# The sum of squares of a feed-forward's norm: one TensorE total behind GpSimd's additions in place of one total per tile

## What was changed

Where the squared tiles are added.

ScalarE writes the square of tile 0 into `ffn_mean` and the other seven into the two buffers as before. GpSimd adds tiles 1 to 7 into `ffn_mean`: 1 to 4 before the front half of the third slab is split, 5 to 7 between its front and its back half. TensorE no longer makes totals in `first_tiles`; it makes one total of `ffn_mean` behind the second of the eight feature steps of the next gate tile.

```diff
+            def squares_added(ks):
+
+                base_n, base_added = PRE["ffn_pre"][1], PRE["ffn_pre"][1] - PRE_ORDER.index("ffn_pre")
+                for k in ks:
+                    pool.wait_ge(n_sq, base_n + k + 1)
+                    if k >= 2:
+                        pool.wait_ge(n_added, base_added + k - 1)
+                    nc.gpsimd.tensor_tensor(ffn_mean[:], ffn_mean[:], tmp[k % 2][:], ALU.add).then_inc(n_added, 1)
...
                 split_next(first + 1)
-                split_front_first(first + 2)
+                if name == "ffn":
+                    squares_added(range(1, 5))
+                split_front_first(first + 2, range(5, KT) if name == "ffn" else ())
                 split_next(first + 3)
...
                 for k in range(tiles):
-                    if totals and k:
-                        total_tile(name, k - 1, 3)
-                    if totals and k == tiles - 1:
-                        total_tile(name, k, 3)
                     pe.wait_ge(n_lo, before + k + 1)
...
+            def ffn_total():
+
+                pe.wait_ge(n_added, PRE["ffn_pre"][1] - PRE_ORDER.index("ffn_pre") + KT - 1)
+                over_features(wide(3), ffn_mean, ones[:]).then_inc(n_sum, 1)
...
-                    tile(0, 0, normed, KT, 2 * (j % 2), late=late).then_inc(w_used, 1)
+                    tile(0, 0, normed, KT, 2 * (j % 2), between=ffn_total if first == j else None, late=late).then_inc(w_used, 1)
...
-                square_tile("ffn_pre", k, x[:, k, :], (x_added, KT + k + 1))
+                square_tile("ffn_pre", k, x[:, k, :], (x_added, KT + k + 1), ffn_mean[:])
```

More of the change, by code:

```diff
@@ L587, in split_slabs, with split_front_first @@
                         split(s, 2 * pr + s + 1)
-            def split_front_first(n):
+            def split_front_first(n, behind_front=()):
                 s, front, back = n % 2, slice(0, HALF), slice(HALF, 1024)
@@ L597, in split_front_first @@
                                         ALU.subtract).then_inc(front_split, 1)
+                squares_added(behind_front)
                 pool.wait_ge(w_used, n - 1)
@@ L860, in kept_busy, with first_tiles @@
                     nc.tensor.matmul(ps[:, 2, 0:P], ident[:], ones[:], start=True, stop=True)
-            def first_tiles(slabs, name, src, busy=22, totals=False):
+            def first_tiles(slabs, name, src, busy=22):
                 tiles, before = PRE[name]
@@ L1250, in _ @@
             pe.wait_ge(y_free, 2 + 2 * KT)
-            first_tiles("ffn", "ffn_pre", normed, 40, True)
+            first_tiles("ffn", "ffn_pre", normed, 40)
             ffn_chunk(0, CHUNK, 1)
@@ L1556, in squares, with square_tile @@
                     nc.scalar.activation(tmp[k % 2][:], src(k), ACT.Square).then_inc(n_sq, 1)
-            def square_tile(name, k, src, ready):
+            def square_tile(name, k, src, ready, first=None):
                 before = PRE[name][1]
@@ L1562, in square_tile @@
                 if k >= 2:
-                    act.wait_ge(n_added, before - PRE_ORDER.index(name) + k - 1)
-                nc.scalar.activation(tmp[k % 2][:], src, ACT.Square).then_inc(n_sq, 1)
+                    act.wait_ge(n_added, before - PRE_ORDER.index(name) + k - (1 if first is None else 2))
+                nc.scalar.activation(tmp[k % 2][:] if k or first is None else first, src, ACT.Square).then_inc(n_sq, 1)
             def post_square(post, k, src):
```

## The program it belongs to

```python
def _rmsnorm(x, g):
    xf = x.astype(jnp.float32)
    y = xf * lax.rsqrt(jnp.mean(xf * xf, axis=-1, keepdims=True) + EPS)
    return (y * g.astype(jnp.float32)).astype(x.dtype)
...
def _swiglu(h, w_gate_up, w_down):
    g, u = jnp.split(h @ w_gate_up, 2, axis=-1)
    return (jax.nn.silu(g) * u) @ w_down
...
    h = _rmsnorm(x, norm_ffn_pre)
    x = x + _rmsnorm(_swiglu(h, w_gate_up, w_down), norm_ffn_post)
```

## Where the time went without the edit

| what | value |
|---|---|
| time, median of 3 runs | 3223.78 us (3219.6 to 3226.76) |
| span of the profiled execution | 3225.5 us |
| TensorE matmul busy | 3076.3 us (95%) |
| VectorE busy | 1733.0 us (54%) |
| ScalarE busy | 1056.4 us (33%) |
| GpSimd busy | 1376.3 us (43%) |

### Its profile

How to read it: one execution, slowest core, us unless ns; L and a number is a source line. 1 busy time by engine, 2 the same in 40 slices (tenths; PEclk the granted TensorE clock), 3 DMA queues, 4 the chain that set the end, 5 groups by cost and what they waited for, 6 DMA issues and landing times.

```text
span 3225.5 us, 37565 instructions
## 1 busy us (share of the span) xinstructions
PE 3076.3 (95%) x13415; PEld 2409.8 (75%) x13426; DVE 1733.0 (54%) x2569; ACT 1056.4 (33%) x1639; POOL 1376.3 (43%) x799
## 2 busy tenths in 40 slices
PE   8999998999998999999999799989999999999998
PEld 6788785668876788888888576758666778877886
DVE  3799965545344522222222731245795676666648
ACT  3321315620334300000000333145676367762221
POOL 3254333334441233434334143265000467777878
PEclk9899999999999999999999899999999999999999
DMA  2022310025110011111111113352431257779774
GB/s 107 27 87 96 141 56 14 1 92 191 62 60 14 33 51 48 46 52 46 52 46 46 42 52 119 108 172 76 114 89 66 98 197 261 261 286 388 248 251 173
DMA packets 118695, 351.96 MB, mean 109 GB/s; under 512 B 12844, under 2 KB 24276, under 8 KB 117816
## 3 DMA queue, kind: packets, MB, share of 16 engines
q1 hardware_dynamic: 92224, 277.65, 25.3%
q10 hardware_dynamic: 26360, 72.84, 6.1%
HBM read 246.61 MB, written 103.57 MB: 109 GB/s over the span
## 4 chain that ended last, share of the span: by engine, by line
PE 72%; DVE 8%; POOL 7%; issue 7%; ACT 4%; DMA 2%; SPq 0%; POOLq 0%; ACTq 0%; DVEq 0%
PE ps L836 20%; PE ps L838 20%; PE ps L837 20%; POOL left_lo L715 4%; PE ps L886 3%; POOL part_in L710 2%; PE ps L1058 2%; PE ps L1396 1%; PE ps L1384 1%; PE ps L1048 1%; DMA x_kept_scratch<-x 1%; PE ps L1369 1%; PE ps L1370 1%; PE ps L860 1%; DMA part_in<-mlp_weights_dram 1%
## 5 line engine op out<-in xcount | busy, mean ns | idle before, releaser
L573 POOL TENSOR_TENSOR w_hi<-w_raw,zero 128x1024 fp32r<-128x1024 f32 x133 | 254.2, 1911 | 943.4 <-PE ps L838 936.9
L836 PE MATMUL ps<-normed_hi,w_hi 128*128 128x512 f32 x976 | 387.0, 396 | 3.4 <-DVE normed_lo L2259 2.3
L838 PE MATMUL ps<-normed_hi,w_lo 128*128 128x512 f32 x976 | 380.0, 389 | 0.0
L837 PE MATMUL ps<-normed_lo,w_hi 128*128 128x512 f32 x976 | 379.8, 389 | 0.0
L715 POOL TENSOR_TENSOR left_lo<-part_in,left_hi 128x512 fp32r<-128x512 f32 x208 | 286.0, 1387 | 140.9 <-ACT left_hi L2065 94.5
L576 POOL TENSOR_TENSOR w_lo<-w_raw,w_hi 128x1024 fp32r<-128x1024 f32 x133 | 338.2, 2543 | 10.4
L836 PEld LDWEIGHTS ps<-normed_hi,w_hi 128*128 128x128 f32 x976 | 183.2, 188 | 46.0 <-issue 8.2
L837 PEld LDWEIGHTS ps<-normed_lo,w_hi 128*128 128x128 f32 x976 | 183.2, 188 | 41.3 <-issue 3.8
L838 PEld LDWEIGHTS ps<-normed_hi,w_lo 128*128 128x128 f32 x976 | 183.2, 188 | 38.5
L836 PE MATMUL ps<-h_hi,w_hi 128*128 128x512 f32 x528 | 207.3, 393 | 1.4 <-ACT wi_t L1610 1.4
L837 PE MATMUL ps<-h_lo,w_hi 128*128 128x512 f32 x528 | 206.2, 390 | 0.0
(11 more groups left out here) (488 smaller groups left out, 7583.1 us busy)
## 6 DMA issues: line engine op xcount, KB each, us to landing
w_raw<-weights_dram SPq DMA_DIRECT2D x164, 512.0 KB, 3.2
part_in<-mlp_weights_dram SPq DMA_DIRECT2D x144, 256.0 KB, 4.6
mlp_parts_scratch<-part_t SPq DMA_DIRECT2D x64, 512.0 KB, 4.7
down_t<-mlp_parts_scratch SPq DMA_DIRECT2D x64, 512.0 KB, 6.4
mlp_parts_scratch<-part_b SPq DMA_DIRECT2D x32, 512.0 KB, 5.0
down_b<-mlp_parts_scratch SPq DMA_DIRECT2D x32, 512.0 KB, 6.8
gates_scratch<-tmp ACTq DMA_DIRECT2D x24, 512.0 KB, 2.6
gated<-gates_scratch ACTq DMA_DIRECT2D x24, 512.0 KB, 5.4
```

What stands on the lines that cost most here:

```text
L573: nc.gpsimd.tensor_tensor(w_hi[s][:], raw[s][:], zero[:, 0:1].broadcast_to([P, 1024]), ALU.add).then_inc(w_rounded, 1)
L836: nc.tensor.matmul(out, sh, mh, start=start, stop=False)
L837: nc.tensor.matmul(out, sh, ml, start=False, stop=False)
L838: return nc.tensor.matmul(out, sl, mh, start=False, stop=stop)
```

## On the chip

About level: a run takes 0.19% more time than it did.

| what | value |
|---|---|
| kernel before, timed beside it | 3227.23 us, median of 10 runs (3219.6 to 3230.02) |
| after the change | 3231.3 us, median of 10 runs (3226.15 to 3236.1) |
| ratio after / before | 1.0019, 95% interval 1.0011 to 1.0026 |
| span of the profiled execution | 3234.3 us |

What follows compares the result with a forecast made beforehand. TensorE's chain bounded the stretch before; after the change VectorE's normed_lo, held by GpSimd, would. The last step ends 5.8 us later, the single total adds 1.72 us: 7.5 us slower, 3231.3 us, range 3223.5 to 3239.

Steps and rivals of the forecast that it cites:

- The sign and the size: Whole kernel: 7.5 us slower, 3231.3 us; chances: slower by over 0.2% 0.58, within 0.2% 0.36, faster 0.06.
- The hold: Norm before the first feed-forward: six whole-tile GpSimd additions delay VectorE's last normed_lo by some 6 x 2.4 = 14.4 us.
- Taking the totals off TensorE: Same norm: eight totals, 13.75 us, leave TensorE's chain; 6.8 us saved if GpSimd does not hold VectorE.
- one step of 2.77 us: End of that norm: TensorE's last 12-matmul step, 2.77 us, follows VectorE's last normed_lo.
- a wait of 1.38 us on ScalarE: Before VectorE's last normed_lo: the 1.38 us wait for ScalarE, itself held by the totals, disappears.
- The single total: Next gate tile: one total adds 1.72 us; the seventh addition is done before it is due.
- The rival: Same norm: GpSimd's additions slip in without holding VectorE, 6.8 us saved, 3217.0 us; faster by over 0.2% had 0.06.

## Review

### Why the prediction was right, and where its terms were off

**The main cause.** The change is slower, by 6.1 us as the ratio of the times has it, because six of GpSimd's seven whole-tile additions hold up VectorE, which feeds TensorE in this stage: it makes normed_lo, without which the step of a tile can't start. Such an addition takes GpSimd 2.43 us (the fifth 3.35), and VectorE's addition to x that meets it takes 3.30 us in place of 1.22. Two runs show it from both sides. The stage is measured from VectorE's first operation of this norm to the end of the next gate tile; it took 53.46 us before and 63.79 us after the change. With the additions narrowed to 8 columns, and all else of the change in place, the stage was 4.93 us shorter than before the change and the kernel took 3218.14 us against 3222.74 us for the kernel before (ratio 0.9983, 0.9972 to 0.9993). With the whole additions put beside the unchanged totals of the kernel before, the stage was 8.66 us longer and the kernel took 3235.41 us (ratio 1.0039, 1.0027 to 1.0052). The Trainium skill, page "SBUF — State Buffer", section "SBUF: two separate sides", says of the port pair that VectorE and GpSimd share that it is "an **exclusive lock**, not a bandwidth split", held for the whole instruction. The trace agrees: of the 1.22 us that VectorE's addition takes alone, 1.08 us lay behind the end of GpSimd's 2.43 us one, and with half the columns, 1.33 us on GpSimd, the wait shrank by the 1.10 us by which GpSimd's instruction was shorter.

**The sign and the size.** 7.5 us slower was forecast, 3231.3 us; the median after the change was 3231.3 us, and the ratio of 1.0019 (1.0011 to 1.0026) is 6.1 us, 3.5 to 8.4. The absolute time agrees to the tenth by luck, since the kernel before was 3223.78 us when the forecast was made and 3227.23 us beside the change. The chance of 0.58 stood on slower by over 0.2%; the ratio lies just inside the band of 0.2%, which had 0.36, and its interval reaches over the edge. The size is luck in part as well: with the clock held at 2.4 GHz the stage was 7.50 us longer than before, the sum that was forecast, but two errors nearly cancel in it. The hold on VectorE was taken 1.9 us too large, and about 1.5 us of a second step were left out; both follow below.

**Taking the totals off TensorE: right, and worth what VectorE leaves.** The forecast took eight totals, 13.75 us, off TensorE's chain, but counted at most 6.8 us as saved, since VectorE's last normed_lo then ends last. With the additions narrowed to 8 columns 4.93 us were saved. The forecast had one step of 2.77 us left behind the last normed_lo. There were nearly two, 4.3 us in that run, because the last two normed_lo come one behind the other, 1.2 us apart, and a step takes 2.7 us.

**The hold: right in kind, a little too large.** The forecast had six additions hold VectorE for their whole length, 6 x 2.4 = 14.4 us, less a wait of 1.38 us on ScalarE that falls away: 13.0 us. Measured, the last normed_lo ended 43.63 us into the stage against 32.49 before, 11.1 us later. An addition costs VectorE 2.08 us and not 2.4: GpSimd had begun 0.21 us before VectorE came, and VectorE's addition ended 0.14 us sooner behind GpSimd's end than its 1.22 us alone would have it. Five times 2.08 us make 10.4 us. The fifth addition followed on GpSimd's split of half a slab; that turn cost VectorE 2.13 us more than the split alone had before the change. Together this is 12.5 us, less the 1.38 us.

**What was left out: the clock.** TensorE's gaps, 1.1 to 3.5 us ahead of steps 1 to 6 (of 0 to 7), were not priced. In the profiled execution the granted clock was at 1.2 GHz from 1101.5 to about 1107.8 us, just when TensorE had become the chain again, and the last two steps took 8.44 us (1101.54 to 1109.98). With ten idle products in each gap the clock stayed at 2.4 GHz, and the stage took 60.96 us in place of 63.79: 2.83 us less. The profiled stage adds up so: the last normed_lo came 11.1 us later; from its end to the end of the steps it took 7.18 us and not 9.76 as before, with the totals between, which is 2.6 us less; the single total took 1.72 us. That makes 10.3 us, more than the 6.1 us by the ratio, and the run with idle products was not measurably quicker in time (1.0025, 1.0015 to 1.0035), so how often the clock falls there is open. The Trainium skill, page "TensorE: Matmul & The Clock Gate", section "What's actually happening", has it that "the default state is throttled, and activity releases the throttle". The trace agrees in that matmuls of 0.43 us came only behind gaps in which TensorE did nothing: behind 2.66 us (step 2), 3.49 us (from the middle of step 4 on) and 2.71 us (step 6 and on into step 7); once the gaps were filled every matmul took 0.23 us. But behind other gaps, of 2.66 us (step 1), 1.10 us and 2.50 us, matmuls took 0.23 us too, so that the gap alone does not tell which step is hit.

**The single total: right.** The forecast counted 1.72 us for it and no wait. GpSimd's seventh addition ended at 1105.02, the total ran at 1112.86 for 1.72 us and waited for nothing, and the up tile behind it was not held.

**The rival: refuted.** The forecast's other side was that GpSimd's additions slip in without holding VectorE, and 6.8 us are saved. Six of VectorE's eight additions to x took 3.28 to 3.30 us in place of 1.22.

### What to carry to other kernels

Before work goes from TensorE to GpSimd, look at what VectorE does in that stretch: an addition that GpSimd does in 2.43 us cost VectorE 2.08 us, though it was on another engine and on other data. Price work on GpSimd that meets a VectorE without a gap as if VectorE did most of it, and look for a stretch in which VectorE waits. Look at what VectorE's operations read, too: those held here read two tiles in SBUF, while one that reads a tile in SBUF and one in PSUM (tmp<-tmp,ps at 1107.72 before the change) took its 1.22 us beside a split of GpSimd of 2.41 us. And count TensorE's own gain only down to the engine that feeds it, here 4.93 us of 12 (13.75 less 1.72).

### What the runs showed of the hardware that was not expected

With the additions narrowed to 8 columns an addition of GpSimd, 0.24 us in five of the seven, took 1.18 us once, from 1083.63 to 1084.81: VectorE's operation for y, which had itself waited for GpSimd's split, ended at 1084.76. So the small operation is held up as well. VectorE's memset of y (128x8192) took 6.88 us before the change, and 6.88 us after it, when GpSimd split half a slab meanwhile in 1.04 and 1.29 us (1.04 and 1.30 before, behind the memset): this operation of VectorE, which reads no tile, neither waited for GpSimd nor held it.
